# Local attention on one core: row sums of the probabilities by repeated halving on POOL instead of in the exponentials

## What was changed

The exponentials no longer write row sums beside their result. POOL makes the sums for a pair of units, eight rows of 128 probabilities in every partition: it adds the two halves of each row into a new tile of eight rows of 64, then halves that in place to 32, 16, 8, 4 and 2 columns, and adds the last two columns into the sums, once for each unit. Each step waits for the one before. The probabilities' buffers now come free for the exponentials when the unit has been transposed and POOL's first addition of the pair has read it; the inverse of the sums waits for POOL's last. POOL starts with three pairs and from then on makes the sums of pair d + 3 ahead of the store of pair d.

```diff
+        b_fold = sb("b_fold", [P, 8, 64])
-        sb("strip_b_end", [P, 896])
+        sb("strip_b_end", [P, 384])
...
+            def row_sums(d):
+                pool.wait_ge(bexp_done, 2 * d + 2)
+                if d > 0:
+                    pool.wait_ge(brow_summed, 2 * d)
+                two = prob_b[:, 2 * (d % 2):2 * (d % 2) + 2, :, :].rearrange("p u c k -> p (u c) k")
+                fold = b_fold[:, :, :]
+                pool.tensor_tensor(fold, two[:, :, 0:64], two[:, :, 64:128], ALU.add).then_inc(brow_read, 1)
+                pool.wait_ge(brow_read, d + 1)
+                for n, half in enumerate((32, 16, 8, 4, 2)):
+                    pool.tensor_tensor(fold[:, :, 0:half], fold[:, :, 0:half], fold[:, :, half:2 * half], ALU.add
+                                       ).then_inc(brow_folded, 1)
+                    pool.wait_ge(brow_folded, 5 * d + n + 1)
+                for u in range(2):
+                    col = b_column(2 * d + u)
+                    last = pool.tensor_tensor(b_sum[:, col:col + 4], b_fold[:, 4 * u:4 * u + 4, 0], b_fold[:, 4 * u:4 * u + 4, 1],
+                                              ALU.add)
+                last.then_inc(brow_summed, 2)
+            for d in range(3):
+                row_sums(d)
             for d in range(B_DOUBLES):
+                if d + 3 < B_DOUBLES:
+                    row_sums(d + 3)
                 store_yb(d)
...
                     if u >= 4:
                         act.wait_ge(bprobsT_done, u - 3)
+                        act.wait_ge(brow_read, (u - 4) // 2 + 1)
...
-                                              bias=b_shift[:, col + c:col + c + 1], scale=SCALE,
-                                              accum_out=b_sum[:, col + c:col + c + 1])
+                                              bias=b_shift[:, col + c:col + c + 1], scale=SCALE)
...
-                dve.wait_ge(bexp_done, (3 + s) * 2 * B_UNITS)
+                dve.wait_ge(brow_summed, (3 + s) * 2 * B_UNITS)
...
                             dve.wait_ge(bprobsT_done, u - 3)
+                            dve.wait_ge(brow_read, (u - 4) // 2 + 1)
```

More of the change, by code:

```diff
@@ L400, in build @@
         bexp_done, bpad_zero = sem("bexp_done"), sem("bpad_zero")
-        bsink_done, bsum_done, brecip_ready = sem("bsink_done"), sem("bsum_done"), sem("brecip_ready")
+        brow_read, brow_folded, brow_summed, bsink_done, bsum_done, brecip_ready = sem("brow_read"), sem("brow_folded"), sem("brow_summed"), sem("bsink_done"), sem("bsum_done"), sem("brecip_ready")
         brecipT_done, brecipT_copied, brecip_stored = sem("brecipT_done"), sem("brecipT_copied"), sem("brecip_stored")
```

## The program it belongs to

```python
proj = x @ w_in                                  # q, k, v and gates of both groups
ya = chunk_relbias_attention(aq, ak, av, rel_bias) * silu(ag)
yb = sliding_window_sink_gqa(rope(bq), rope(bk), bv, sinks) * silu(bg)
h = alpha * x + concat(ya, yb) @ w_out
h = h + sigmoid(h @ w_gate) * (p @ w_ple)
out = layer_norm(h)

def sliding_window_sink_gqa(q, k, v, sinks):     # each chunk of 64 queries sees its own chunk and the one before
    scores = einsum(q, k_band) * 64 ** -0.5      # 128 keys
    probs = softmax(concat([scores, sink]))[..., :-1]
    return einsum(probs, v_band)
```

## The kernel as it stood

| | |
|---|---|
| time, median of 3 runs | 2571.3 us (2571.18 to 2573.99) |
| span of the profiled execution | 2567.7 us |
| PE busy in the span | 2472.8 us (96%) |
| DVE, ACT, POOL busy | 1701.1, 1196.3, 380.1 us |
| exponentials of group B, first to last start | 1554.5 to 1697.7 us |

### Profiler output for the unedited kernel

One profiled execution on the slowest core, in us unless ns is written; L12 is line 12 of the kernel. 1 busy time (PEld: TensorE's weight loads), 2 busy tenths in 40 slices (PEclk: granted clock), 3 DMA queues, 4 the chain that ended last, 5 costly groups with the idle time before them and its releaser, 6 DMA issues. The chain is left out here.

```text
span 2567.7 us, 37923 instructions
## 1 busy us (share of the span) xinstructions
PE 2472.8 (96%) x13620; PEld 2158.5 (84%) x13620; DVE 1701.1 (66%) x3215; ACT 1196.3 (47%) x2438; POOL 380.1 (15%) x226
## 2 busy tenths in 40 slices
PE   6999999999999999999999999979999999999997
PEld 4779888888889888899999998867888888888886
DVE  7887788868886888388888886884343434343434
ACT  4343434343434443288888887973232323232322
POOL 0100000000000000000000000132535353535351
PEclk9999999999999999999999998989999999999998
DMA  3655265535653564666665547976444545444440
GB/s 128 210 158 159 101 206 168 160 111 191 183 138 129 188 178 123 200 201 201 209 197 181 171 135 258 323 221 133 120 116 119 116 119 116 118 117 120 115 110 25
DMA packets 352693, 402.52 MB, mean 157 GB/s; under 512 B 83856, under 2 KB 257056, under 8 KB 346784
## 3 DMA queue, kind: packets, MB, share of 16 engines
q1 hardware_dynamic: 348544, 390.34, 51.4%
q0 software_dynamic: 4000, 10.25, 1.2%
HBM read 265.50 MB, written 136.07 MB: 156 GB/s over the span
## 5 line engine op out<-in xcount | busy, mean ns | idle before, releaser
L1655 DVE TENSOR_TENSOR y_lo<-y_raw,y_hi 128x1024 fp32r<-128x1024 f32 x32 | 39.2, 1225 | 390.0 <-ACT y_hi L1152 390.0
L939 POOL DMA_DIRECT2D yb_d<-y_b x32 | 20.4, 637 | 1582.7 <-ACT y_b L1194 1573.5
L1555 DVE CUSTOM_DVE_ANT_0 prob<-psum,bias 128x640 f32<-128x640 f32 (+4 forms) x256 | 199.1, 778 | 74.8 <-issue 74.2
L1123 ACT ACTIVATE prob<-prob,small 128x640 f32<-128x640 f32 (+4 forms) x256 | 203.9, 797 | 62.1 <-DVE small L1555 62.1
L994 ACT ACTIVATE wop_hi<-w_raw 128x512 fp32r<-128x512 f32 x272 | 165.4, 622 | 132.8 <-DVE w_raw L1293 104.4
L1757 PE MATMUL psum<-xs_lo_b,wop_hi 128*128 128x512 f32 x528 | 206.2, 391 | 0.0
L1757 PE MATMUL psum<-wo_hi,y_hi 128*128 128x512 f32 x512 | 203.5, 397 | 2.2 <-DVE wo_lo L1650 1.5
L1571 DVE TENSOR_TENSOR pt_lo<-psum,pt_hi 128x640 fp32r<-128x640 f32 (+4 forms) x256 | 199.2, 778 | 4.1 <-ACT pt_hi L1132 4.1
L1757 PE MATMUL psum<-wo_lo,y_hi 128*128 128x512 f32 x512 | 200.5, 392 | 0.0
L1757 PE MATMUL psum<-wo_hi,y_lo 128*128 128x512 f32 x512 | 200.4, 391 | 0.0
L1757 PE MATMUL psum<-wg_hi,hT_hi 128*128 128x512 f32 x512 | 199.4, 390 | 0.0
(11 more groups left out here) (213 smaller groups left out, 6461.0 us busy)
## 6 DMA issues: line engine op xcount, KB each, us to landing
w_raw<-in_w_blocks SPq DMA_DIRECT2D x152, 256.0 KB, 4.2
qk_d<-stage_out SPq DMA_DIRECT2D x72, 512.0 KB, 4.5
v_d<-stage_out SPq DMA_DIRECT2D x64, 320.0 KB, 2.3
bq_d<-stage_out SPq DMA_DIRECT2D x64, 256.0 KB, 3.9
g_d<-stage_out SPq DMA_DIRECT2D x64, 256.0 KB, 2.3
ya_d<-y_a SPq DMA_DIRECT2D x128, 128.0 KB, 2.5
bq<-bq_d SPq DMA_DIRECT2D x32, 512.0 KB, 5.5
y_two<-ya_d SPq DMA_DIRECT2D x32, 512.0 KB, 4.7
```

The source lines that it names most:

```text
L939: pool.dma_start(yb_d[pair * P:pair * P + 4 * HEAD, t0:t0 + 4 * CHUNK].rearrange("(h d) t -> d h t", d=HEAD), y_b[y_rows(d), d % 2, :, :]) ...
L1123: act.activation(prob[:, r, NBW - n * P:NBW], prob[:, r, NBW - n * P:NBW], ACT.Exp, bias=a_low(r), scale=-1.0, accum_out=a_sum[:, s, t:t + ...
L1555: dve.tensor_tensor_reduce(out=prob[:, r, NBW - n * P:NBW].rearrange("p (a b) -> p a b", a=2), in0=psum[:, 0:2, 0:n * P // 2], in1=bias[:, ...
L1655: dve.tensor_tensor(y_lo[:, :, :], y_raw[:, s, :, :], y_hi[:, :, :].bitcast(f32), ALU.subtract).then_inc(y_split, 1)
```

## Forecast, written ahead of the run

ScalarE bounds the local attention before, POOL's 4.9 us a pair after; TensorE bounds the output stage. 2571 plus 12 (+5 last exponential, +5 first tile, +2 VectorE beside POOL) gives 2583 us, range 2560 to 2608.

## On the chip

New time over old: 1.0100, so slower.

The kernel takes 2596.9 us (median of 4 runs) where the kernel before takes 2571.2 us in the same comparison: a ratio of 1.0100, with a 95% interval of 1.0086 to 1.0114, so 25.6 us slower. 2583 us and a range of 2560 to 2608 were forecast; the direction was right, and the loss is twice the 12 us of the sum.

A forecast was written before the change was run, and what follows sets the result against it.

The forecast's parts named there:

- the direction: Whole kernel: slower than the kernel before, given a chance of 0.62.
- the 12 us of the sum: Whole kernel: +5 at the last exponential, +5 at the output stage's first tile, +2 for VectorE beside POOL, added to 2571.
- ACT was the pace, and the removal is worth about 12 us: Middle of local attention: ScalarE sets the pace; dropping accumulator readings wins at most 12 us before TensorE is next.
- POOL's chain of 4.9 us a pair: Local attention: steps 3.75, waits 0.5 and store issue 0.64 us make 4.9 a pair, above 4.5, so POOL becomes the pace.
- the faster outcome of 2561 us: POOL's short additions cost 100 ns less each, a pair fits 4.1 us, 13 us gained, 3 given back; faster had 0.24.
- The two pairs that probabilities are buffered hide some 8 us: Local attention: of 13 us more from POOL's pace, buffering hides some 8, leaving +5 us at the last exponential.
- +5 us at the last exponential: End of local attention: POOL's slower pace adds 13 us, some 8 hidden by buffered probabilities, so +5 us.
- The first tile stands behind the last sums, about +5 us: Start of output stage: its first tile waits on POOL behind late last sums and feeds TensorE, about +5 us.
- the two terms of +5: POOL's pace at the last exponential, +5 us, and the output stage's first tile behind the last sums, about +5 us.
- Waits of VectorE and POOL for each other, about +2 us: VectorE's subtraction beside POOL's additions can stretch, as the weights' did: about +2 us likeliest, up to 30 at worst.
- POOL's waits for ACT, put at nothing: Local attention: POOL's excess was taken as 32 x 0.4 us, 13 us, with no term for waiting on ACT.

## Afterwards

### Why the direction was right and the loss twice as large

**The main cause.** POOL needs 4.87 us for the sums and the store of a pair of units, and ACT had needed 4.5 us with the sums inside its exponentials; since POOL also prepares the first tile of the output stage behind the last sums, the end of its chain, not the last exponential, sets when the output stage starts. In the six profiles of this study the span ends 867.4 to 871.7 us behind the start of that tile, while the start itself moves by 39 us. With five of the six additions of the sums left out the kernel took 2568.3 us instead of 2596.9: 28.6 us less, a little more than all of the loss.

**ACT was the pace, and the removal is worth about 12 us: right.** The prediction gave at most about 12 us until TensorE is next. Without any sums the kernel took 2559.1 us, 12.1 under the kernel before, with TensorE busy for 40.00 and 38.70 us of two stretches of 40. The records of the accumulator's reading come to 223 ns each, but most of that lies under the next exponential: in the timelines the exponentials of a unit start about 0.34 us apart with it and 0.25 without. Taking the records' busy time off ACT would have promised too much.

**POOL's chain of 4.9 us a pair: right.** A line through two longer additions gave 3.75 us for the steps; they took 3.66, so short additions that cost 100 ns less each, the condition of the faster outcome of 2561 us, did not occur. The pair, with the waits between its steps and the issue of the store, took 4.87 us. On the slope, the Trainium skill ("GPSIMD Engine Reference", "3.1 Elementwise — side-by-side cycle accounting") states about 2.6 cycles an element at 1.2 GHz for this operation, by which an element would take 2.2 ns, an estimate. By the trace it is (1295 - 216) / (512 - 16) = 2.2 ns, so the two agree.

**"The two pairs that probabilities are buffered hide some 8 us": this step failed.** The prediction had the chain cost 13 us and took 8 off, because the exponentials could run ahead of the sums by the buffered pairs: +5 us at the last exponential. The first to the last exponential grew by 15.3 us: 10.3 us more than this term gave, of the 13 us by which the span's growth of 25.0 exceeds the 12 of the sum. There was no lead, because DVE's shift, an instruction of 128x4 on the way to each exponential, waited for POOL's 512-element addition once in a pair (735 ns on average against 234), and that held ACT to POOL's step. But the wait was not what cost the time. With the shift in a form that didn't wait (154 ns) the lead was there, 6.2 us at the last exponential, ACT waited for POOL's additions directly, and the kernel still took 2594.8 us, not told apart from 2596.9 by the intervals of the two. A lead over the slowest engine is worth something only if the next stage hangs on the one that leads. Here it hangs on the slowest engine itself, so nothing was to be taken off for the buffers.

**"The first tile stands behind the last sums, about +5 us": right in kind, its size by luck.** From the last exponential to the tile 2.6 us became 8.1, so +5.5. That held only because there was no lead. With the shift in the form that didn't wait the tile stood 13.9 us behind the last exponential, +11.3, and started 166.2 us behind the first exponential against 166.6 with the shift as it was: the two terms of +5 were one, the lateness of POOL's last sums. With the tile ahead of the last sums the kernel took 2585.6 us, 11.3 us less by the medians and 5.3 by the profiles counted from the first exponential, so the place in POOL's order is worth about what was said or more.

**Waits of VectorE and POOL for each other, about +2 us: of the right kind, in the wrong place.** The term named VectorE's subtraction, after the example of the weights. In the middle of the local attention the subtraction took 684 ns before and after, so nothing came of it there. Beside the subtraction that splits the weights POOL's own steps stretched: the five halvings of its last pair took 4.08 us instead of 2.28. The small shift, which met POOL in every pair, was not named. The Trainium skill ("SBUF — State Buffer", "Who interferes with whom") has VectorE and GpSimd share a pair of ports that one of them holds for a whole instruction, and counts the shift's operation, with its input and output in SBUF, and operations on two tensors in SBUF among those of VectorE that can contend; one with a single input in SBUF, outside the modes that use both ports, does not. The trace agrees: in a pair of the changed kernel the shift ended with POOL's addition, 1645.00 against 1644.97 us, and the form with an input in PSUM took 154 ns on average with the same additions on POOL.

**POOL's waits for ACT, put at nothing.** POOL's lateness at the tile, 22.2 us, is also more than its chain: beyond the first one, its first additions waited 7.3 us for ACT in all, 4.2 at the start of the stage and 3.0 around the inverse of the first half's sums. The prediction let the chain run without a pause. With the shift in the form that didn't wait these waits were 3.9 and 0.5 us, so the second part went with the shift's wait and the first did not.

### What to carry to other kernels

When work moves to an engine that is nearly idle, add up that engine's own queue from its first to its last instruction, and look at what stands behind it there: if the next stage's first work does, the whole excess counts, and buffers ahead of it hide nothing. A reduction by halving pays the fixed part of an instruction at each step: here a step of 16 elements still took 216 ns, and the five halvings took 1.97 us, more than the 1.29 us of the first addition that reads all of the data. Before POOL gets additions in a stage, look for VectorE's small SBUF instructions on the critical path there: here one of 0.23 us came to last as long as POOL's addition of 1.29 us.

### What was not expected of the hardware

A VectorE instruction of 128x4, 234 ns on average in the kernel before, took up to 1.45 us beside a POOL addition of 1.29 us. Starting first did not spare it. In the timeline of the changed kernel:

```profile
1672.69 0.65 POOL L940 DMA_DIRECT2D yb_d<-y_b  x1 [0.34 <-POOL b_sum L980]
...
1673.24 1.44 DVE L1661 TENSOR_SCALAR b_shift<-small,sink_sb 128x4 f32<-128x4 f32 x1
...
1673.35 1.29 POOL L972 TENSOR_TENSOR b_fold<-prob_b 128x512 f32<-128x512 f32 x1
```

The shift began 0.11 us ahead of the addition, while POOL was issuing a store, and still ended with the addition, at 1674.68 us. Why is not shown. And the two sides can slow each other: beside VectorE's splitting of the weights, POOL's five halvings took 4.08 us in the changed kernel and 7.21 us with the first tile moved ahead, against 2.28 us.
